# Split weight tiles interleaved in pairs, read by TensorE at a step of two floats

## The diff under test

In each split unit, tiles 2i and 2i+1 are interleaved float by float by the host, so that column j of tile 2i lies at float 256i + 2j and column j of tile 2i+1 at 256i + 2j + 1. TensorE reads the 128 columns of a tile at a step of two floats. The split on ScalarE and VectorE works on a unit as before, on 1024 contiguous floats per partition. The raw units keep their layout.

```diff
@@ product, on TensorE
             def product(n, tile, out_cols, v_hi, v_lo, start, stop, frees):
 
-                at = slice(tile * P, (tile + 1) * P)
+                at = slice(tile // 2 * 2 * P + tile % 2, (tile // 2 + 1) * 2 * P, 2)
                 hi, lo = w_hi[:, n % SPLIT, at], w_lo[:, n % SPLIT, at]
                 first = pe.matmul(out_cols, hi, v_hi, start=start, stop=False)
@@ _lay_weights, on the host
             w[U_DOWN + unit, :, t] = tile(down, f, d * P)
+    for n in SPLIT_UNITS:
+        w[n] = w[n].reshape(P, TILES // 2, 2, P).transpose(0, 1, 3, 2).reshape(P, TILES, P)
     return w.reshape(UNITS, P, TILES * P)
```

## The program it belongs to

```python
def reference(x, c, ...):
    cond = jax.nn.silu(c)
    mod = cond @ ada_w[0] + ada_b[0]
    sh1, sc1, gt1, sh2, sc2, gt2 = [m[:, None, :] for m in jnp.split(mod, 6, axis=-1)]
    h = rmsnorm(x, ln_mix_g[0]) * (1.0 + sc1) + sh1
    b_gate, c_gate, xh = jnp.split(h @ sc_in, 3, axis=-1)            # 1024 -> 3072
    y = (b_gate * causal_dwconv(c_gate * xh, sc_conv)) @ sc_out      # 1024 -> 1024
    x = x + gt1 * y
    h = rmsnorm(x, ln_ffn_g[0]) * (1.0 + sc2) + sh2
    u, g = jnp.split(h @ ffn_up, 2, axis=-1)                         # 1024 -> 2 x 2816
    return x + gt2 * ((jax.nn.silu(causal_dwconv(u, ffn_conv)) * g) @ ffn_down)
```

## Where the time went without the edit

| what | value |
|---|---|
| time, median of 3 runs | 321.94 us |
| span of the profiled execution, slowest core | 319.0 us |
| spans of all 8 cores | 318.1 to 319.0 us |
| mean granted TensorE clock of the cores | 0.999 to 1.000 of full |
| TensorE matmul rows busy | 302.7 us, 95% of the span, 2440 instructions |
| TensorE weight load rows busy | 294.5 us, 92% |
| VectorE busy | 242.5 us, 76% |
| ScalarE busy | 166.8 us, 52% |
| HBM read | 77.69 MB, 247 GB/s over the span |
| chain that ended last, by engine | TensorE 68%, DMA 11%, VectorE 9%, issue 6%, ScalarE 4% |

### Profiler output for the unedited kernel

One profiled execution on the slowest core, in us unless ns is written; L12 is line 12 of the kernel. 1 busy time (PEld: TensorE's weight loads), 2 busy tenths in 40 slices (PEclk: granted clock), 3 DMA queues, 4 the chain that ended last, 5 costly groups with the idle time before them and its releaser, 6 DMA issues.

```text
span 319.0 us, 7024 instructions; the slowest of 8 cores (318.1 to 319.0 us)
## 1 busy us (share of the span) xinstructions
PE 302.7 (95%) x2440; PEld 294.5 (92%) x2440; DVE 242.5 (76%) x410; ACT 166.8 (52%) x296; POOL 3.9 (1%) x10
## 2 busy tenths in 40 slices
PE   6877679999999999999999999999999999999996
PEld 3867678899999999999999999999999999999995
DVE  0689993899999999999699999977787764545510
ACT  3455545454445587687486766556464563333300
POOL 1200000000000000100000000000000000000000
PEclk9999999999999999999999999999999999999999
DMA  6999999999999999987749999897795668755100
GB/s 175 310 322 333 354 335 300 327 334 330 338 335 313 333 332 340 340 277 185 212 139 273 240 254 273 255 251 233 215 261 178 217 195 220 226 172 133 36 18 17
DMA packets 22645, 79.20 MB, mean 248 GB/s; under 512 B 2513, under 2 KB 3665, under 8 KB 22610
## 3 DMA queue, kind: packets, MB, share of 16 engines
q1 hardware_dynamic: 22610, 78.75, 79.7%
HBM read 77.69 MB, written 1.05 MB: 247 GB/s over the span
## 4 chain that ended last, share of the span: by engine, by line
PE 68%; DMA 11%; DVE 9%; issue 6%; ACT 4%; DVEq 0%; SPq 0%; ACTq 0%
PE ps L867 21%; PE ps L871 20%; PE ps L870 20%; PE ps L879 6%; DMA ada<-ada_t 5%; DVE ada L601 3%; DMA raw<-weights 3%; DMA x<-x_t 2%; DVE w_lo L663 2%; ACT w_hi L419 2%; DVE h_lo L656 1%; DVE x L695 1%; DVE h L646 1%; ACT shift L444 1%; DVE mid_lo L701 1%
## 5 line engine op out<-in xcount | busy, mean ns | idle before, releaser
L867 PE MATMUL ps<-h_hi,w_hi 128*128 128x258 f32 (+2 forms) x448 | 127.3, 284 | 9.2 <-DVE h_lo L637 8.0
L870 PE MATMUL ps<-h_lo,w_hi 128*128 128x258 f32 (+2 forms) x448 | 125.8, 281 | 0.0
L871 PE MATMUL ps<-h_hi,w_lo 128*128 128x258 f32 (+2 forms) x448 | 125.6, 280 | 0.0
L663 DVE TENSOR_TENSOR w_lo<-raw,w_hi 128x1024 fp32r<-128x1024 f32 x92 | 111.1, 1218 | 2.5 <-ACT w_hi L419 2.2
L419 ACT ACTIVATE w_hi<-raw 128x1024 fp32r<-128x1024 f32 x92 | 96.3, 1051 | 31.8 <-PE ps L867 27.4
L867 PEld LDWEIGHTS ps<-h_hi,w_hi 128*128 128x128 f32 x448 | 84.2, 188 | 11.4 <-issue 11.3
L871 PEld LDWEIGHTS ps<-h_hi,w_lo 128*128 128x128 f32 x448 | 84.5, 189 | 0.0
L870 PEld LDWEIGHTS ps<-h_lo,w_hi 128*128 128x128 f32 x448 | 84.1, 188 | 0.1
L867 PE MATMUL ps<-mid_hi,w_hi 128*128 128x256 f32 (+2 forms) x288 | 81.0, 281 | 0.4 <-DVE mid_lo L707 0.4
L871 PE MATMUL ps<-mid_hi,w_lo 128*128 128x256 f32 (+2 forms) x288 | 80.2, 278 | 0.0
L870 PE MATMUL ps<-mid_lo,w_hi 128*128 128x256 f32 (+2 forms) x288 | 80.2, 278 | 0.0
(11 more groups left out here) (82 smaller groups left out, 207.4 us busy)
## 6 DMA issues: line engine op xcount, KB each, us to landing
raw<-weights SPq DMA_DIRECT2D x98, 512.0 KB, 6.8
ada<-ada_t SPq DMA_DIRECT2D x48, 512.0 KB, 13.8
x<-x_t SPq DMA_DIRECT2D x2, 520.0 KB, 5.6
out_t<-work SPq DMA_DIRECT2D x8, 128.0 KB, 3.5
cols_sb<-cols SPq DMA_DIRECT2D x1, 77.5 KB, 9.3
work<-c_row SPq DMA_DIRECT2D x1, 4.0 KB
```

Source lines behind the costliest of these rows:

```text
L663: dve.tensor_tensor(w_lo[:, n % SPLIT, :], raw[:, n % RAW, :], w_hi[:, n % SPLIT, :].bitcast(F32), ALU.subtract).then_inc(w_lo_made, 1)
L867: first = pe.matmul(out_cols, hi, v_hi, start=start, stop=False)
L870: pe.matmul(out_cols, hi, v_lo, start=False, stop=False)
L871: op = pe.matmul(out_cols, lo, v_hi, start=False, stop=stop)
```

## Expected

TensorE was taken to bound the kernel, its matmul spacing set by the moving operand's stream with loads hidden beside it. The sum was 321.9 + 2208 x 0 = 321.9 us, range 319.5 to 334 us.

## Timing with the edit

Change in run time: +2.1%.

With the change the kernel takes 329.03 us (median of 5), before it takes 321.92 us (median of 5). The ratio is 1.0213, with a 95% interval from 1.0198 to 1.0227: slower by 7.1 us. The cores' spans went from 318.1 to 319.0 us to 325.5 to 327.5 us, at a granted clock of 0.994 to 1.000.

What follows compares the result with a forecast made beforehand.

Steps and rivals of the forecast that it cites:

- TensorE as the bound, and nothing else moved: Where the change acts, TensorE rows are busy 302.7 of 319.0 us; no work moves between engines, nothing is removed.
- The stream of the moving operand sets the spacing, with some 7 ns on top: Late in the kernel, matmuls start 113 ns apart: 107 ns for 256 columns plus some 7 ns, next load running alongside.
- a load of 128 columns, at an estimated one per cycle, occupies TensorE for 53 ns: Weight loads of split tiles: estimated 53 ns; even twice that, 107 ns, would just fit between starts 113 ns apart.
- The bound that the prediction had: One-column products in unsplit float form: 48 loads of 86 columns take 4.5 us busy, 94 ns each, bounding load occupation.
- The named way to slower: Strided read over twice as long or disturbing the stream: spacing 113 to about 125 ns, 26 us more; slower, chance 0.30.

## Afterwards

### Why the prediction missed the direction

The main cause: a weight load occupies TensorE, and at a step of two floats it does so for about 117.6 ns instead of 111.4 ns (read where the matmuls were cut so short that only the load was left). That is more than the 113.3 to 114 ns in which a matmul of 256 moving columns used to be followed by the next, and 984 such matmuls now start every 120.0 ns, which was 113.7 ns in the mean. That is 6.2 of the 7.1 us by which the kernel became slower (321.92 to 329.03 us), and with the step only on those matmuls the spans of cores at the full clock grew by about 6.2 us. The load's 117.6 ns account for 3.9 of the 6.3 ns, or 3.8 us; the cause of the other 2.4 us is open.

- TensorE as the bound, and nothing else moved: right. The other engines' busy times and the order of instructions stayed, and TensorE's busy time took up the loss, 302.7 to 310.4 us.
- "The stream of the moving operand sets the spacing, with some 7 ns on top": not as it was meant. With 248 moving columns instead of 256 the spacing was the same 113.3 ns, with 224 it was 111.6 ns and with 128 it was 111.4 ns; of the 113.3 ns the load alone takes 111.4. How long the matmul of 256 columns would take without a load beside it was not measured.
- That a load of 128 columns, at an estimated one per cycle, occupies TensorE for 53 ns, and that even one of twice the time (107 ns) would just fit in the 113 ns between two starts: this is the step that failed. The contiguous load takes 111.4 ns, 0.87 ns for each column, two cycles of 2.4 GHz and not one; there was no room of 60 ns but one of 1.9 ns, and an increase of 6 ns was enough. The bound that the prediction had, 94 ns for loads of 86 columns in one-column products of unsplit floats, or 1.09 ns a column and 140 ns for 128, had pointed at a load of the size of the matmul, and it was set aside for the estimate. The Trainium skill, page "TensorE: Matmul & The Clock Gate", section "LDWEIGHTS (loading the stationary operand)", has a load take its columns / 1.2 ns, 107 ns for 128; by that rule the load nearly fills the 113 ns. The trace agrees within 5% at the full clock, with 111.4 ns; at half the clock the load took 213.4 ns.
- The named way to slower, that the strided read takes over twice the time or disturbs the stream, with 12 ns for each matmul and 348 us: right that a longer load raises the spacing, wrong in that it has to double. The load grew by 6.2 ns, or 6%, and the cost was 6.3 ns in 984 matmuls and about 1 ns or less in the 1224 with 258 and 260 columns, which already started every 120 ns. The 26 us priced there were three to four times the measured 7.1 us.

Why the step costs what it costs: at a step of four floats the load took 233 ns, the same at a granted clock of 1.00 and 0.50, while a contiguous load went from 111.4 to 213.4 ns when the clock fell from 1.00 to 0.50. So there are two limits, one of TensorE by the column (0.87 ns at the full clock) and one that does not follow its clock, 233 / 128 = 1.82 ns for each float at a step of four; that this second one is the delivery of the floats is an inference. Count it by pieces of four neighbouring floats, 16 bytes: a step of four touches a new piece with every float, a step of two with every second, contiguous floats with every fourth. By 1.82 ns a piece the estimate is 64 x 1.82 = 117 ns at a step of two, against the measured 117.6 ns, and 58 ns for contiguous floats, hidden behind the 111.4 ns. Two more readings fit this: at the full clock a stepped load grew by 0.90 ns for each column between 64 and 128 columns, near half of 1.82, and at half the clock, where TensorE's own limit is 213.4 ns, the step of two cost nothing. A step of two is thus only just past the crossing. The Trainium skill, page "SBUF — State Buffer", in its note on 16-byte lines in the section "Door 1: The DMA port swizzle (why `[64,N]` ≈ `[32,N]`)", says that two hits in a line are needed for full bandwidth and that each new line costs. Step four, one hit in a line, agrees with it, at twice the time; step two, with two hits, should be free by that rule and costs 6.2 ns here, so the measurement decides. That the unit is a line of 16 bytes is the page's; the runs show only the times at the three steps.

Open: the longer of matmul and load does not give the last few nanoseconds. It does not say why 256 columns at step two give 120.0 ns and not the floor's 117.6 ns (248 columns do give 117.7 ns), 2.4 ns x 984 = 2.4 us of the loss; why 258 columns stood at 120.2 ns over a contiguous load of 111.4 ns, and went to 121.2 ns; or why contiguous tiles with 256 columns, in a kernel with no stepped tile, ran at 113.3 to 114 ns on some cores and at 117.7 ns on others, all at the full clock. The kernel before had the shorter of the two on every core throughout its last stage; the loss is counted from there.

### What to carry to other kernels

Before counting on a weight load to hide behind its matmul, find what the load occupies: shorten the moving operand until the spacing of starts stops falling. Here, with fp32r tiles, 128 columns of weights and 256 moving columns, the load (111.4 ns) lay within 2 ns of the spacing (113.3 ns), so nearly all that was added to it showed. Keep the columns of a stationary tile contiguous; a step of two floats cost 2.1% of this kernel, and a step of four doubled each load (233 ns, and 569.2 us for a kernel with all split tiles read so and part of its last products cut short).

### What the runs showed of the hardware that was not expected

- The row of a contiguous weight load is 188 ns long at the full clock, while its occupation is 111.4 ns; only the spacing of starts in the shortened matmuls showed that. The row's growth to 195 ns was of the size of the loss (6 to 7 ns a matmul).
- With 258 or 260 moving columns the spacing is 120 ns, with 256 it is 113.3 to 114 ns: two columns more cost 6 ns or more, where two cycles of 2.4 GHz would be 0.8 ns.
- At half the granted clock a step of two costs nothing: loads of 96 columns came every 160.0 ns and loads of 128 columns every 213.4 ns, at step one and at step two. A step of four costs 233 ns at either clock.
- The same contiguous matmuls of 256 columns, at the full clock, can run at 113.3 to 114 ns or at 117.7 ns. With no stepped tile in the kernel three of eight cores held the slower spacing through every such product of the up projection that they ran at the full clock; with the step only on the products with 258 and 260 columns, every other contiguous output of 256 columns there had it.
